# A decoder block on eight cores: the projection phase re-ordered, its stores issued by ScalarE, and the loads ahead of the MLP moved

## The edit

Rounds run to J = 13 now. Values of own groups are made in rounds 2, 4, 5, 7, 8, 10, 11 and 13 (`OWN_V`), those of the halo ahead of its keys. Keys and values go through three PSUM banks, and `mix` through one bank in two halves. `mix`, `gate_shift` and `gate` run a round later (`mixed`), in slots 0 and 1; `z_stats`, `z_rs` and `z_scale` a slot later. `gelu` follows ACT's evictions of slot 0. x has five buffers. SP's list in this phase holds loads alone, and ACT issues the 28 stores. The casts of `w_ff1` are halved: eight halves in rounds 4 to 11, the other eight in passes 0 to 3; those of `w_ff2` come two a pass in passes 4 to 11. `wof` is loaded in passes 6 to 9, a gain is folded every eight slots of passes 7 to 9, `square_attn` is eight instructions behind the casts of its pass, the second mixed tile and the first parts of `w_ff1` are loaded in pass 10, and the output projection starts in slot 6 of pass 11.

```diff
+    xt.append(place("xt4", [128, 1024], F32))
...
+    def mixed(J):
+        return J - 3 if J - 3 in GG_IX else None
+    OWN_V = dict(zip([J for J in range(2, 14) if J - 1 in GG_IX or J == 13], GG))
     def h_tiles(J):
         v = lambda j: [("v", j, r, half) for r in range(4) for half in range(2)]
         if 0 <= J - 1 < 12 and (J - 1) not in GG_IX:
-            t = [("k", J - 1, m) for m in range(6)] + v(J - 1)
-            return [t[0:4], t[4:7], t[7:11], t[11:14]]
-        if J - 4 in GG_IX:
-            return [v(J - 4)[2 * i:2 * i + 2] for i in range(4)]
+            t = v(J - 1) + [("k", J - 1, m) for m in range(6)]
+            return [t[0:4], t[4:8], t[8:11], t[11:14]]
+        if J in OWN_V:
+            return [v(OWN_V[J])[2 * i:2 * i + 2] for i in range(4)]
         return [[], [], [], []]
...
-        bank = 2 + h % 2
+        bank = 1 + h % 3
...
-            if k >= 4:
-                items += prologue_items(0, k - 4)
+            if k >= 6:
+                items += prologue_items(0, k - 6)
+    FOLD_AT = {(7 + i // 3, 4 + i % 3 * 8): i for i in range(8)}
-    CASTS = [[2 * P, 2 * P + 1] for P in range(5)] + [[5 + P] for P in range(5, 11)] + [[]]
+    CASTS = [("w1", 4 + i // 2, i % 2) for i in range(8)] + [("w2", i, 0) for i in range(16)]
...
+            if a >= 5:
+                sp.wait_ge(ss_done, a - 4)
+                sp.wait_ge(xs_done, a - 4)
+            sp.dma_start(out=xt[a % 5][:], in_=src[row0:row0 + 128, :]).then_inc(xt_in[a % 5], 16)
+        load_x_tile(0)
         sp.dma_start(out=g1bc[:], in_=g1_d).then_inc(g1_in, 16)
-        for a in range(4):
+        for a in range(1, 5):
             load_x_tile(a)
-        for J in range(16):
+        for J in range(14):
             for i in range(4):
                 n = J * 4 + i
-                if n + 4 < 48:
-                    load_x_tile(n + 4)
-                if i >= 2 and J in (3, 6, 9, 12):
-                    store_k(J // 3 - 1, i - 2)
-                if i == 0 and 1 <= J < 15:
-                    j = J - 2 if J - 2 in VG_IX and J - 2 not in GG_IX else J - 5
-                    if j in VG_IX:
-                        store_v(j)
-                if i == 2 and J - 4 in GG_IX:
-                    store_gate(J - 4)
+                if n + 5 < 48:
+                    load_x_tile(n + 5)
+            if J == 4:
+                sp.dma_start(out=hm[:], in_=hmask_d).then_inc(hm_in, 16)
+                sp.dma_start(out=gcol[:], in_=gcol_d).then_inc(gcol_in, 16)
-                sp.wait_ge(w1s_out[g], 16)
+                sp.wait_ge(w1s_out[g], 32)
...
-        store_v(VG[11])
-                load_wof(0)
-                load_wof(1)
+            if P == 8:
+                load_wof(4)
             if P == 9:
+                load_wof(7)
+            if P == 10:
                 sp.wait_ge(wo_done, 8)
                 sp.dma_start(out=mixT[1][:], in_=mixs[1]).then_inc(mixT_in[1], 16)
                 issue_w1(0, 0)
@@ -654,15 +640,13 @@
...
-            if P == 8:
-                for i in range(2, 5):
-                    load_wof(i)
+            if 6 <= P < 9:
+                load_wof((0, 2, 5)[P - 6])
-                for i in range(5, 8):
-                    load_wof(i)
+            if 6 <= P < 9:
+                load_wof((1, 3, 6)[P - 6])
...
-            gp.tensor_tensor(out=sq[:], in0=mixT[T % 2][:], in1=mixT[T % 2][:], op=ALU.mult).then_inc(sq_done, 1)
+            for c in range(8):
+                gp.tensor_tensor(out=sq[:, c, :], in0=mixT[T % 2][:, c, :], in1=mixT[T % 2][:, c, :], op=ALU.mult).then_inc(sq_done, 1)
...
+        def cast(what, i, half):
+            if what == "w1":
+                if half == 1:
+                    gp.wait_ge(w1s_out[i], 16)
+                gp.dma_start(out=w1s[i, :, 4 * half:4 * half + 4, :], in_=w_ff1[i, :, 4 * half:4 * half + 4, :]).then_inc(w1s_out[i], 16)
+            else:
+                h, g = units2[i]
+                if h == 1:
+                    gp.wait_ge(w2s_out[g], 16)
+                gp.dma_start(out=w2s[h, g], in_=w_ff2[h, g]).then_inc(w2s_out[g], 16)
...
+        for i in range(2):
+            gp.wait_ge(ss_done, 4 + 2 * i)
+            gp.dma_start(out=wv[:, i], in_=w_v[i]).then_inc(wv_in[i], 16)
         for p in range(6):
-            gp.wait_ge(ss_done, 5 + p)
+            gp.wait_ge(ss_done, 8 + p)
             gp.dma_start(out=wk[:, p], in_=w_qk[p, :, 1]).then_inc(wk_in[p], 16)
...
+        for J in range(2, 14):
             if J in (8, 10):
                 load_weights(J // 2 - 4)
             if 4 <= J < 12:
                 gp.wait_ge(ss_done, 4 * J)
-                gp.dma_start(out=w1s[J - 4], in_=w_ff1[J - 4]).then_inc(w1s_out[J - 4], 16)
-            if j is not None:
-                z_center(j)
-                gate_shift(j)
-                gate(j)
+                cast("w1", (J - 4) // 2, J % 2)
+            if mixed(J) is not None:
+                gate_shift(mixed(J))
+                gate(mixed(J))
+            if gated(J) is not None:
+                z_center(gated(J))
...
-            for i in CASTS[P]:
-                gp.wait_ge(bias_done, P * 24 + 14 + 5 * (i - CASTS[P][0]))
-                h, g = units2[i]
-                if h == 1:
-                    gp.wait_ge(w2s_out[g], 16)
-                gp.dma_start(out=w2s[h, g], in_=w_ff2[h, g]).then_inc(w2s_out[g], 16)
+            for i in range(2):
+                gp.wait_ge(bias_done, P * 24 + 14 + 5 * i)
+                cast(*CASTS[2 * P + i])
...
-            if h >= 2:
-                h_left(pe, h - 2)
+            if h >= 3:
+                h_left(pe, h - 3)
...
-        def mix(j):
+        def mix(j, b):
+            if b == 0:
+                pe.wait_ge(zn_done, G + 1)
+            if G == 0 and b == 0:
+                pe.wait_ge(rows_done, 1)
             else:
-                pe.wait_ge(rows_done, 1)
-            for b in range(2):
-                for g in range(4):
-                    m = pe.matmul(ps[:, b, :].rearrange("p (b c) -> p b c", c=256)[:, :, g * 64:(g + 1) * 64], lhsT=wsT[:, g, :],
-                                  rhs=zn[:, 2 * b:2 * b + 2, g * 64:(g + 1) * 64], start=True, stop=True)
+                pe.wait_ge(lngm_done, 2 * G + b)
+            for g in range(4):
+                m = pe.matmul(ps[:, 0, :].rearrange("p (b c) -> p b c", c=256)[:, :, g * 64:(g + 1) * 64], lhsT=wsT[:, g, :],
+                              rhs=zn[:, 2 * b:2 * b + 2, g * 64:(g + 1) * 64], start=True, stop=True)
             m.then_inc(mix_mm, 1)
...
-        for J in range(15):
+        for J in range(14):
             for i in range(4):
-                if i == 3 and gated(J) is not None:
-                    mix(gated(J))
                 if J < 12:
                     transpose_x(J * 4 + i)
                 if i == 0 and J - 4 in GG_IX:
@@ -1069,7 +1061,12 @@
                     uz(J - 1, i)
                 for k in h_tiles(J)[i]:
                     h_tile(k)
-        for k in PRE:
+                if i < 2 and mixed(J) is not None:
+                    mix(mixed(J), i)
+        for k in PRE[:4]:
+            fill(k)
+        transpose_g(GG[7])
+        for k in PRE[4:]:
...
+        def store_k(rnd, i):
+            for m in range(3 * i, 3 * i + 3):
+                h_left(act, HT_IX[("k", 3 * rnd + 2, m)])
+            act.dma_start(out=khs[:, rnd, 3 * i:3 * i + 3, :], in_=hst[i][:]).then_inc(khs_out[i], 16)
+        def store_v(j):
+            h_left(act, HT_IX[("v", j, 3, 0)])
+            h_left(act, HT_IX[("v", j, 3, 1)])
+            kind, r = group(j)
+            row0 = r * 512 + (2048, 4096, 0)[kind]
+            act.dma_start(out=vrs[:, row0:row0 + 512, :].rearrange("q (n r) c -> n q (r c)", r=4),
+                         in_=vst[VG_IX[j] % 2][:].rearrange("n q r c -> n q (r c)")).then_inc(vrs_out[VG_IX[j] % 2], 16)
+        def store_gate(j):
+            G = GG_IX[j]
+            act.wait_ge(gst_done, G + 1)
+            act.dma_start(out=mixs[row_tile(j), :, 6:8, :], in_=gst[:]).then_inc(gst_out, 16)
-        for J in range(15):
+        for J in range(14):
             j = gated(J)
             for i in range(4):
                 n = J * 4 + i
-                if j is not None and i == 0:
-                    gelu(j)
+                if n < 48 and n % 2 == 0:
+                    evac_x(n)
                 if n + 3 < 48:
                     norm_x(n + 3)
-                if n < 48 and n % 2 == 0:
-                    evac_x(n)
-                if j is not None and i == 0:
-                    z_square(j)
-                if j is not None and i == 1:
-                    z_rs(j)
                 for k in h_tiles(J)[i]:
                     if HT_IX[k] % 2 == 0:
                         evac_h(k)
+                if j is not None and i == 0:
+                    gelu(j)
+                    z_square(j)
+                if j is not None and i == 2:
+                    z_rs(j)
+                made = {t[:2] for ts in h_tiles(J - 1) for t in ts}
```

(30 more changed lines are left out.)

74 lines of the change are left out of this document (20 added, 54 removed).

## The program it belongs to

```python
def reference(x, norm1_g, w_in, sgu_ln_g, ..., w_ff1, w_ff2, final_norm_g):   # x: 4 x 8192 x 1024
    hn = rms_norm(x, norm1_g)
    proj = hn @ w_in                       # q, k, v: 12 heads of 64; u, z: 4 groups of 64
    attn = mixture_of_dilations(q, k, v, slopes)      # causal windows (128, 1), (512, 4), (2048, 16)
    gmlp = chunked_spatial_gating(u, z, ...)          # gelu(u) * (causal 128 x 128 mix of layer_norm(gelu(z)) + b)
    mixed = concat([rms_norm(attn, attn_out_g), rms_norm(gmlp, gmlp_out_g)])
    h = x + mixed @ w_out
    h = h + square(relu(rms_norm(h, norm2_g) @ w_ff1)) @ w_ff2      # 1024 -> 4096 -> 1024
    return rms_norm(h, final_norm_g)
```

## Where the time went without the edit

| | before |
|---|---|
| median of 3 runs (lowest to highest) | 1937.01 us (1931.02 to 1944.0) |
| the profiled execution | 1934.94 us; span of its slowest core 1933.9 us |
| PE busy | 1746.4 us (90%) |
| ACT, DVE, POOL busy | 876.6, 869.2, 424.9 us |
| first phase | 0 to 396.07 us |
| attention | 396.07 to about 905 us |
| MLP | about 905 to 1933.9 us |
| DMAs | 299.46 MB, mean 155 GB/s |

### Its profile

How to read it: one execution, slowest core, us unless ns; L and a number is a source line. 1 busy time by engine, 2 the same in 40 slices (tenths; PEclk the granted TensorE clock), 3 DMA queues, 4 the chain that set the end, 5 groups by cost and what they waited for, 6 DMA issues and landing times.

```text
span 1933.9 us, 33630 instructions; the slowest of 8 cores (1917.7 to 1933.9 us)
## 1 busy us (share of the span) xinstructions
PE 1746.4 (90%) x11460; PEld 911.7 (47%) x11460; DVE 869.2 (45%) x1226; ACT 876.6 (45%) x1517; POOL 424.9 (22%) x357
## 2 busy tenths in 40 slices
PE   3677876899999997887899999999999999999997
PEld 2344544556556654544444444444444444444443
DVE  3545554348999997988412303214123032140102
ACT  4544453258999998875412313313223032131221
POOL 1212111200000000110322423314234133142330
PEclk9798998999999999998999999999999999999999
DMA  9585856256766577642635464356552643555433
GB/s 214 131 144 141 137 155 123 64 126 150 171 154 144 121 177 176 155 123 65 219 120 183 155 229 152 121 186 228 168 183 108 228 159 134 187 208 180 135 128 114
DMA packets 184132, 299.46 MB, mean 155 GB/s; under 512 B 115360, under 2 KB 134176, under 8 KB 174112
## 3 DMA queue, kind: packets, MB, share of 16 engines
q1 hardware_dynamic: 178176, 265.29, 43.1%
q0 software_dynamic: 5792, 32.02, 11.5%
HBM read 288.40 MB, written 57.67 MB: 179 GB/s over the span
## 4 chain that ended last, share of the span: by engine, by line
PE 68%; ACT 12%; issue 8%; DMA 7%; DVE 4%; ACTq 0%; SPq 0%; DVEq 0%
PE ps L1054 23%; PE ps L968 22%; ACT P L1170 6%; PE ps L948 6%; PE ps L886 5%; PE ps L931 4%; DMA xt<-x_halo 3%; PE ps L1021 2%; DMA xt<-x_own 2%; PE ps L994 2%; ACT acc L1178 2%; PE ps L865 1%; PE ps L880 1%; PE ps L954 1%; ACT junkx L1097 1%
## 5 line engine op out<-in xcount | busy, mean ns | idle before, releaser
L968 PE MATMUL ps<-hn2T,W1b 128*128 128x512 bf16 x2048 | 456.6, 380 | 2.3 <-ACT rl L1218 2.3
L1054 PE MATMUL ps<-W2b,aT 128*128 128x512 bf16 x2048 | 443.3, 379 | 0.0
L760 POOL TENSOR_TENSOR aT<-rl 128x512 bf16<-128x512 f32 x256 | 273.8, 1081 | 529.4 <-ACT rl L1218 529.2
L1054 PEld LDWEIGHTS ps<-W2b,aT 128*128 128x128 bf16 x2048 | 200.4, 98 | 241.6
L968 PEld LDWEIGHTS ps<-hn2T,W1b 128*128 128x128 bf16 x2048 | 199.3, 98 | 240.9 <-issue 5.5
L1170 ACT ACTIVATE P<-ps 128x1024 bf16<-128x1024 f32 x288 | 283.5, 1023 | 32.0 <-PE ps L994 30.7
L1218 ACT ACTIVATE rl<-ps 128x512 f32<-128x512 f32 x256 | 151.3, 597 | 275.7 <-PE ps L968 232.8
L1461 DVE TENSOR_TENSOR h<-h,ps 128x512 f32<-128x512 f32 x64 | 44.0, 688 | 508.8 <-PE ps L1054 508.8
L1224 ACT ACTIVATE junkc<-h 128x512 bf16<-128x512 f32 x64 | 40.3, 630 | 402.8 <-DVE h L1461 396.1
L1420 DVE TENSOR_TENSOR P<-P,wt 128x1024 bf16<-128x1024 bf16 x288 | 205.1, 712 | 24.7 <-ACT P L1170 24.1
L1021 PE MATMUL ps<-P,vaug 128*128 128x128 bf16 (+1 forms) x1920 | 178.9, 233 | 18.7 <-DVE acc L1448 12.9
(11 more groups left out here) (95 smaller groups left out, 1447.2 us busy)
## 6 DMA issues: line engine op xcount, KB each, us to landing
W1b<-w1s SPq DMA_DIRECT2D x64, 1024.0 KB, 8.7
W2b<-w2s SPq DMA_DIRECT2D x128, 512.0 KB, 7.2
vaug<-vrs SPq DMA_DIRECT2D x36, 512.0 KB, 6.2
xt<-x_own SPq DMA_DIRECT2D x32, 512.0 KB, 8.6
h<-x_res SPq DMA_DIRECT2D x32, 512.0 KB, 7.4
out<-ot SPq DMA_DIRECT2D x32, 512.0 KB, 6.3
vrs<-vst SPq DMA_DIRECT2D x12, 768.0 KB, 5.9
xt<-x_halo SPq DMA_DIRECT2D x16, 512.0 KB, 8.5
```

The costliest lines, as they stand in the source:

```text
L760: gp.tensor_tensor(out=aT[:, f, :], in0=rl[n % 2][:], in1=rl[n % 2][:], op=ALU.mult).then_inc(aT_done, 1)
L968: m = pe.matmul(ps[:, bk, :], lhsT=W1b[w1_buf(n)][:, c, cc * 128:(cc + 1) * 128], rhs=hn2T[T % 2][:, c, :], start=c == 0, stop=c == 7)
L1054: m = pe.matmul(ps[:, blk, :], lhsT=aT[:, f, blk * 128:(blk + 1) * 128], rhs=W2b[n % NW2][:, cc, :], start=g == 0 and cc == 0, stop=g == 7 ...
```

## A guess before measuring

It took PE's waits in the 396 us first phase, and slow-clock matmuls behind them, as the bound. Terms summed to -85.8 from 1934.94, giving 1849, or 1851 as median; forecast 1836 to 1868 (0.55), range 1830 to 1893.

## On the chip

Faster: a run takes 3.0% less time than it did.

| | before | after |
|---|---|---|
| median (lowest to highest) | 1938.18 us (1931.02 to 1944.0, four runs) | 1879.56 us (1878.13 to 1879.7, three runs) |
| the profiled execution | 1934.94 us, span 1933.9 us | 1878.13 us, span 1877.0 us (core 5) |
| PE's first matmul of the projections, slowest core | 396.07 us | 328.49 us |

The ratio is 0.9697, with a 95% interval of 0.9655 to 0.9738: 58.6 us less, where I had forecast 87.

A forecast was written before the change was run, and what follows sets the result against it.

The forecast's parts named there:

- rival 2: First phase: the gate's store lands after 15 us, each of three waits costs 10 us more: +30, 1881 us; chance 0.11.
- Start to round 4: Start-up, 105.49 us before: round 4 begins at 92 us, -13.5 (bounds -3.5 and -19.5).
- The three periods: Rounds 4 to 12, 268.89 us before: about 73 us a period, 219 for three, -50 (bounds -71 and -17).
- The DMA term: In the three periods: 4 us a period left for x, with DMA engines busy 55 us of a shorter period.
- The gate's store: Where two gated rounds follow each other: DVE waits for the store to land, taken as 6 us; about 2 us, three times.
- The halo round's wait: In halo rounds: ACT is away about 7.5 us; three banks leave 3 us of wait, two banks 9.0.
- Rival 1: First phase: x stays late because DMA engines, not SP's order, hold it; periods 261 us, 1893 in all; chance 0.13.
- rival 3: First phase: ACT is held in its 28 store issues; slower from 6.1 us each, 1978 at 7.60; chance 0.03.
- Casts into the attention: Attention passes: POOL goes from 16 cast issues to 24, DMA share from 0.71 to about 0.77; 0 (to +3) us.
- Folds: Fold work spread over three passes, ACT's idle time takes up some: -4 us (bounds -7, 0).
- The square in pieces: Pass 9: `square_attn` in eight pieces, DVE has 3.0 us idle per pass: -4 us (bounds -8, 0).
- The square of pass 11: Moved behind the casts: removes a stall at slot 1, but ACT's third ReLU waits for `square_relu`; -2 us (bounds -7, +6).

The follow-up runs named there:

- four_buffers: gate_slot1 with x in four buffers, as before the change, instead of five: 1867.7 us, ratio 0.9665 to the kernel before.
- two_banks: gate_slot1 with first-phase key and value tiles in two PSUM banks, as before the change, instead of three: 1890.0 us, ratio 0.9777.
- gate_slot1: The changed kernel with ACT issuing the gate's store in slot 1 of a round instead of slot 3: 1861.4 us, ratio 0.9612.
- stores_on_sync: The changed kernel with all 28 first-phase stores on SP's list, same slots, behind that slot's x load: 1866.7 us, ratio 0.9639.
- w1_whole: The changed kernel with the last four w_ff1 tiles cast whole, one in each of passes 0 to 3, instead of halves: 1876.5 us, ratio 0.9680.
- seam_before: gate_slot1 with folds, squares, loads and slots around the MLP as before the change, halved casts kept: 1863.5 us, ratio 0.9603.
- weights_first: gate_slot1, square_ahead, w1_whole combined, pass 10's 3 MB spread, and attention weights of pass P+2 issued ahead of pass P's casts: 1845.8 us, ratio 0.9533.
- square_ahead: The changed kernel with pass 11's second square, in eight pieces, ahead of the two casts on POOL: 1875.1 us, ratio 0.9681.
- whole_rounds: gate_slot1 with w_ff1 cast whole in rounds 4 to 11 and w_ff2 cast by the schedule before the change: 1860.5 us, ratio 0.9604.

## Looking back

### Why the prediction was right in its range and 28 us off in its middle

The time, 1879.6, lies nearer to rival 2's 1881 than to the 1851 forecast. That it is so near is luck: rival 2's mechanism gave half of its 30 us, and 13 us more were lost behind B by steps of which no rival spoke. All bounds together give 1811 at the low end, not the 1814 of the prediction.

- *Start to round 4*: -8.6 where I had -13.5. Right in kind. Taken back singly, the fifth buffer costs 5 us there (four_buffers) and the third bank 7 (two_banks).
- *The three periods*: 220.3 us where I had 219, but terms were wrong and cancelled. The DMA term, 4 us a period, came to nothing: from round 4 on ACT waits for x on no core. The gate's store was mis-sized: 2 us in each of three places, where PE waited 5.08 and 8.72, and with the clock behind it the stretch lost 15 us (gate_slot1). This is rival 2's mechanism at half its price; the sign that the prediction had set for it, 10 us of wait for `gst`, was nearly met on the slowest core (8.7) and met on core 3 (10.0). My error was to take the landing time near its minimum of the earlier trace rows, and to argue that other stores had left earlier; the two that mattered took 10.4 and 14.0 us.
- *The halo round's wait* came out at 2.7 us for values in two of the three rounds, near the 3 of my term, and in each of the three rounds some 2 us more for DVE's part of the keys, which I didn't have. The price between two banks and three was read wrongly and came out by luck: the 9.0 of the earlier trace rows is the total of three halo rounds, 3 us each, and I used it as one round's. two_banks raises PE's waits from 11.1 us to 23.0 in all, 4 a period, and with the matmuls at the lower level behind them it costs the 6 that I had.
- *Rival 1* fell with the x waits. What it had from the Trainium skill, "DMA: Bandwidth & Descriptors", section "Issuing engines are not separate DMA queues" (another issuing engine saves only the time to start a DMA), agrees with the runs in the first phase: stores_on_sync and gate_slot1 have the same A to B, 211.2 and 211.5. It just didn't entail late x. What freed x isn't shown: with the stores back on SP, with four buffers, or with whole casts x is in time all the same, but for the few waits named above, and no run takes back two of the three.
- *Where the periods' gain comes from* is shown in part. Of the 75 us that A to B fell up to gate_slot1, the third bank holds 18 and the halved casts 19.5, each taken back by itself, and the tail 10; the other 28 no run divides.
- *ACT's issues*: 0.33 us for a gate's store, as forecast; rival 3 fell.
- *The tail*: -10.4 for -10.3.
- *Casts into the attention*: 0 to +3 forecast, +5.3 measured (up to 11 in the other kernels with halved casts). I counted issues and bytes, not the halves' 120 packets each or POOL's wait for the first half; w1_whole takes 3.7 of it back. B to C0 (+2.0) was in no term, and its cause is open.
- *Folds*: -4 forecast; C6 to C9 shows -3.1 against before and -5.6 against seam_before.
- *The square in pieces*: -4 forecast, -2.2 measured, and the reason was a queue that I didn't follow. The pieces take 11.19 us beside DVE where the whole took 7.03, and the next weights stand behind them on POOL. With the weights ahead (weights_first) the same pieces are worth 5.8.
- *The square of pass 11*: this step had the wrong sign and the wrong path. The stall at its start went away as forecast, 5.03 us on each core in C10 to D; but D to E grew by 8.5, so the two give about +3.5 where I had -2 (bounds -7, +6). I had ACT's third ReLU wait for `square_relu`, and it did, 3.81 us. What PE waited for was DVE: its multiplication by the bias was held 9.07 to 9.73 us by POOL's products, PE waited 4.3 to 5.2, and the matmuls behind ran at the lower level (1.01 us at clock 0.50 for eight that take 0.61). square_ahead takes 6.9 back.
- *The 3 MB moved from pass 9 to pass 10* had no term in my sum at all. They made the wait of 3.3 to 5.9 us for values, and spread out they are worth 4.1. They also hide that the stall of pass 11 went away: C10 to D moved by -0.2 in all.
- *Slot 6 for slot 4*: -2 forecast. No run takes it back alone; PE's waits in front of the output projection fell from 2.4 us to 1.2 as medians of the cores.

Up to the projections the sum was off by 6 us of 74; behind them I had -12 and got +10.7, so 23 of the 29 us lie behind the projections. Of the signs that the prediction named, x in time, SP's list waiting for x buffers alone, ACT's short issues and passes 8 and 9 at 42 us (41.1 and 43.7) came; the projections at 312 (328.5) and a clock near 1.00 in all periods did not. With weights_first C6 to E is 321.0 against 333.4 before, -12.4. That this is the sum that I had forecast for the seam is luck: it takes the three further edits of that stretch.

### What to carry to other kernels

When a step moves on an engine's list, write down what now stands behind it there and when that is needed: a gate's store, a load of weights and loads of values were ready, or could have been, and stood behind something else. When it moves beside another engine's work, ask what the two do to each other there. A store whose buffer is needed again is issued as soon as its data are there: its place in the issuing engine's list was worth 15 us here. Which engine starts it made no difference up to the projections, and 1 to 2 us behind them, again by what stood behind the last store. A stall of PE is priced with the matmuls at the lower clock behind it. A row of waits gives a total: divide by its times before it becomes a price.

### What the runs showed of the hardware that I had not expected

- With whole casts of `w_ff1` (1 MB each as bf16, one a round) for halves SP's and ACT's transfers landed later: on the slowest core about twice as late (x 16.3 us for 7.6, values 10.8 for 5.9, gates 11.7 for 5.8), over the eight cores 1.3 to 1.8 times (whole_rounds against gate_slot1). The kernel before has the same whole casts in longer rounds, and there x took 7.1 us.
- Eight pieces of a product took POOL 8.02 us behind the casts of pass 11 and 11.19 beside DVE's scaling in pass 9, where the whole product took 7.03. By the Trainium skill, "SBUF — State Buffer", section "Who interferes with whom", the instruction that is issued second blocks until the first has ended. The trace agrees for one whole product: DVE waits to its end. For pieces it doesn't go so simply: in pass 9 both engines get through (1.48 us a piece for 1.03, DVE's multiplications 0.92 for 0.68), in pass 11 one instruction of DVE was held through six pieces and the three products behind them (core 5). Why the two differ no run here shows.
- A cast of half a tile took 120 packets more than half of a whole tile's cast.
- Behind 3 MB of loads one issue on SP lasted up to 10.64 us, where half of all take 0.32 to 0.60 (core 5); with the 3 MB spread it took 2.86 at most. SP's list is held by long issues as well as by its waits.
